# First modulation tiles in four slots, loaded as shift and scale pairs, and the narrow product placed inside the in-projection

## The edit

- The ring of the first 16 tiles has four slots: two more lie behind x in the space that the in-projection's output takes later. From the first in-projection tile on it is two slots again.
- The tiles come in the order 0, 8, 1, 9, ...: each pair is the shift and the scale of the same two chunks. Each pair is turned into bank 4 or 5 in alternation, and the loop of TensorE over pairs is unrolled.
- x is multiplied by the reciprocal root ahead of the modulation; VectorE then adds the bias and applies scale and shift to two chunks as each pair is turned.
- The narrow product is called at slot 4 of the in-projection (behind the first half of job 2), its copies by ScalarE follow job 2, and the S5 output product, which writes the same bank, waits for these copies. Its weights are loaded behind the first two in-projection tiles.

```diff
--- before.py
+++ after.py
@@ -128,6 +128,7 @@
         hT = at(HT, KC * T).rearrange("p (c t) -> p c t", t=T)
         ring_flat = [at(RING + s * KC * WT, KC * WT) for s in range(2)]
         ring = [at(RING + s * KC * WT, KC * WT).rearrange("p (c n) -> p c n", c=KC) for s in range(2)]
+        ada_ring = ring + [at(x, KC * WT).rearrange("p (c n) -> p c n", c=KC) for x in (ZF + KC * T, ZF + KC * T + KC * WT)]
         zF = at(ZF, Z_N * T).rearrange("p (c t) -> p c t", t=T)
         xT = at(ZF, KC * T).rearrange("p (c t) -> p c t", t=T)
         sq = at(GV, 2 * T).rearrange("p (b t) -> p b t", t=T)
@@ -325,6 +326,7 @@
 
         cond_in, x_in, small_in = sem("cond_in"), sem("x_in"), sem("small_in")
         ring_in = [sem(f"ring{s}_in") for s in range(2)]
+        ada_in = ring_in + [sem(f"ada{s}_in") for s in range(2, 4)]
         consts_made, masks_made = sem("consts_made"), sem("masks_made")
         silu_made, silu_clear = sem("silu_made"), sem("silu_clear")
         dve_step, act_step, pool_step = sem("dve_step"), sem("act_step"), sem("pool_step")
@@ -333,8 +335,7 @@
         mod1_made = sem("mod1_made")
         ada_made, ada_out, ada_turned = sem("ada_made"), sem("ada_out"), sem("ada_turned")
         prod_made, prod_out = sem("prod_made"), sem("prod_out")
-        wsmall_clear, wsmall_in, small_made, small_out = (sem("wsmall_clear"), sem("wsmall_in"), sem("small_made"),
-                                                          sem("small_out"))
+        wsmall_in, small_made, small_out = sem("wsmall_in"), sem("small_made"), sem("small_out")
         z_made, z_out = sem("z_made"), sem("z_out")
         gla_state_in, gla_stored = sem("gla_state_in"), sem("gla_stored")
         gla_lin, gla_ln, gla_dist, gla_exp, gla_kdec = (sem("gla_lin"), sem("gla_ln"), sem("gla_dist"),
@@ -447,9 +448,9 @@
         Y_Z, Y_ADA, Y_OUT, Y_END = 16, 16 + len(TILES), 48 + len(TILES), 56 + len(TILES)
 
         def ring_fills(y):
-            return 16 * (y // 2 + 1)
-
-        S5_TURN, S5_FIRST, GLA_LIN, GLA_TURN = 7, 17, 84, 94
+            return 16 * (Y_Z // 4 + (y - Y_Z) // 2 + 1)
+
+        SMALL, S5_TURN, S5_FIRST, GLA_LIN, GLA_TURN = 4, 7, 17, 84, 94
 
         def s5_slot(i):
             return 22 + 3 * i
@@ -485,11 +486,13 @@
                 return prod_made, 2 * (y - Y_OUT) + 2
 
             def load(y):
-                if y >= 2:
-                    sp.wait_ge(*spent(y - 2))
+                if y >= 4:
+                    sp.wait_ge(*spent(y - 4 if y < Y_Z + 2 else y - 2))
                 if y < Y_Z:
-                    w = a["w_ada"][y]
-                elif y < Y_ADA:
+                    w = a["w_ada"][y // 2 + 8 * (y % 2)].rearrange("p (c n) -> p c n", c=KC)
+                    sp.dma_start(ada_ring[y % 4], w).then_inc(ada_in[y % 4], 16)
+                    return
+                if y < Y_ADA:
                     kind, n = TILES[y - Y_Z]
                     w = a["w_f" if kind == "f" else "w_v"][n]
                 elif y < Y_OUT:
@@ -505,12 +508,12 @@
             sp.dma_start(xT, a["xT"]).then_inc(x_in, 16)
             for y in range(Y_Z):
                 load(y)
-            sp.wait_ge(wsmall_clear, 1)
+            load(Y_Z)
+            load(Y_Z + 1)
+            sp.wait_ge(consts_made, 4)
             for lo, n, dst in ((0, 16, 0), (16, 6, 32), (22, 6, 64)):
                 sp.dma_start(wsmall[:, :, dst:dst + n],
                              a["w_s"].rearrange("p (c n) -> p c n", c=KC)[:, :, lo:lo + n]).then_inc(wsmall_in, 16)
-            load(Y_Z)
-            load(Y_Z + 1)
             sp.wait_ge(s5_clear, 1)
             for k in range(2):
                 for g in range(2):
@@ -623,9 +626,8 @@
             step(pool.tensor_tensor(fold9[:, 0:NCOND], fold9[:, 0:NCOND], ident[:, 96:96 + NCOND], ALU.add))
             pool.iota(iota[:, :], [[1, P]], base=0, channel_multiplier=0,
                       allow_small_or_imprecise_dtypes=True).then_inc(consts_made, 1)
-            pool.memset(wsmall, 0.0).then_inc(wsmall_clear, 1)
-            pool.wait_ge(consts_made, 3)
-            pool.wait_ge(wsmall_clear, 1)
+            pool.memset(wsmall, 0.0).then_inc(consts_made, 1)
+            pool.wait_ge(consts_made, 4)
             step(pool.memset(gvT[TS:P, 4], 0.0))
             step(pool.memset(s_B[:, 0:2], 0.0))
             pool.memset(s_CT, 0.0).then_inc(s5_clear, 1)
@@ -812,13 +814,13 @@
             act.wait_ge(s5_ang, 1)
             act.activation(s_par[:, 4], s_par[:, 4], ACT.Sin).then_inc(s5_trig, 1)
             act.activation(s_par[:, 5], s_par[:, 5], ACT.Sin).then_inc(s5_trig, 1)
-            act.wait_ge(small_made, 1)
-            act.activation(rows[0:16, 0], PS[0:16, 3072:3072 + T], ACT.Copy).then_inc(small_out, 1)
-            act.activation(rows[0:HEADS, 1], PS[32:32 + HEADS, 3072:3072 + T], ACT.Identity,
-                           bias=gbias[:, 0:1]).then_inc(small_out, 1)
-            act.activation(rows[0:HEADS, 2], PS[64:64 + HEADS, 3072:3072 + T], ACT.Identity,
-                           bias=gbias[:, 1:2]).then_inc(small_out, 1)
-
+            def small_rows():
+                act.wait_ge(small_made, 1)
+                act.activation(rows[0:16, 0], PS[0:16, 3072:3072 + T], ACT.Copy).then_inc(small_out, 1)
+                act.activation(rows[0:HEADS, 1], PS[32:32 + HEADS, 3072:3072 + T], ACT.Identity,
+                               bias=gbias[:, 0:1]).then_inc(small_out, 1)
+                act.activation(rows[0:HEADS, 2], PS[64:64 + HEADS, 3072:3072 + T], ACT.Identity,
+                               bias=gbias[:, 1:2]).then_inc(small_out, 1)
 
             def s5_turned():
                 for k in range(2):
@@ -907,6 +909,8 @@
                         act.wait_ge(gla_stored, 96)
                         act.wait_ge(gla_kvs, 3)
                     job_out(job, u)
+                    if job == SMALL // 2:
+                        small_rows()
                     if job == (S5_TURN - 1) // 2:
                         s5_turned()
                     if job == (GLA_LIN - 1) // 2:
@@ -1166,18 +1170,24 @@
                 dve.wait_ge(root_made, n0 + 1)
                 step(dve.reciprocal(rstd[:, :], rstd[:, :]))
 
-            def modulated(hT, src, gain, shift, scale):
-
-                step(stt(sc9, mod[:, scale:scale + KC], 1.0,
-                         vec[:, gain:gain + KC].unsqueeze(2).broadcast_to([P, KC, NCOND]), ALU.add, ALU.mult))
-                step(tt(hT, src, rstd[:, :].unsqueeze(1).broadcast_to([P, KC, T]), ALU.mult))
-                for c in range(KC):
-                    ins = ts(hT[:, c, 0:TP], hT[:, c, 0:TP], sc9[:, c, 0:1], mod[:, shift + c, 0:1], ALU.mult, ALU.add)
-                step(ins)
-                hs = hT[:, :, TP:T].rearrange("p c (b t) -> p c b t", t=SLEN)
-                wide = [P, KC, NSEQ, SLEN]
-                step(tt(hs, hs, sc9[:, :, 1:NCOND].unsqueeze(3).broadcast_to(wide), ALU.mult))
-                return tt(hs, hs, mod[:, shift:shift + KC, 1:NCOND].unsqueeze(3).broadcast_to(wide), ALU.add)
+            def modulated_pair(i):
+
+                turned = bank(4 + i % 2, 0, 4 * NCOND).rearrange("p (k c n) -> p k c n", k=2, n=NCOND)
+                dve.wait_ge(ada_turned, 2 * i + 4)
+                for k, c0 in enumerate((2 * i, KC + 2 * i)):
+                    ins = tt(mod[:, c0:c0 + 2], turned[:, k],
+                             vec[:, V_BADA + c0:V_BADA + c0 + 2].unsqueeze(2).broadcast_to([P, 2, NCOND]), ALU.add)
+                ins.then_inc(mod1_made, 1)
+                dve.wait_ge(mod1_made, i + 1)
+                cs = slice(2 * i, 2 * i + 2)
+                step(stt(sc9[:, cs], mod[:, KC + 2 * i:KC + 2 * i + 2], 1.0,
+                         vec[:, V_NG1 + 2 * i:V_NG1 + 2 * i + 2].unsqueeze(2).broadcast_to([P, 2, NCOND]), ALU.add, ALU.mult))
+                for c in range(2 * i, 2 * i + 2):
+                    ts(hT[:, c, 0:TP], hT[:, c, 0:TP], sc9[:, c, 0:1], mod[:, c, 0:1], ALU.mult, ALU.add)
+                hs = hT[:, cs, TP:T].rearrange("p c (b t) -> p c b t", t=SLEN)
+                wide = [P, 2, NSEQ, SLEN]
+                step(tt(hs, hs, sc9[:, cs, 1:NCOND].unsqueeze(3).broadcast_to(wide), ALU.mult))
+                return tt(hs, hs, mod[:, cs, 1:NCOND].unsqueeze(3).broadcast_to(wide), ALU.add)
 
             def mix_low(c):
                 dve.wait_ge(mix_hi_made, MIX.index(c) + 1)
@@ -1197,9 +1207,10 @@
             dve.wait_ge(x_in, 16)
             dve.wait_ge(small_in, 48)
             inverse_root(0, 3)
-            ins = modulation(0, 32, bank(4, 0, 288), 16)
-            step(ins)
-            modulated(hT, xT, V_NG1, 0, 16).then_inc(norm_made, 1)
+            step(tt(hT, xT, rstd[:, :].unsqueeze(1).broadcast_to([P, KC, T]), ALU.mult))
+            for i in range(8):
+                ins = modulated_pair(i)
+            ins.then_inc(norm_made, 1)
             dve.wait_ge(norm_made, 1)
 
 
@@ -1887,7 +1898,7 @@
                     pe.wait_ge(ada_out, 16 + u - 1 + 3)
```

(38 more changed lines are left out.)

## The computation

```python
def _layer(x, c, st, p):
    ...
    mod = jax.nn.silu(c.astype(jnp.float32)) @ w_ada + b_ada
    sh1, sc1, g1, sh2, sc2, g2 = jnp.split(mod, 6, axis=-1)
    h = _rms(x, norm_gain[0]) * (1.0 + sc1[:, None]) + sh1[:, None]
    z = h @ w_in
    gq, gk, gv, gg, gr, mq, mk, mv, mo, mi, mf, su = _split_cols(z)
    o_gla, s_gla = _gla(gq, gk, gv, gg, gr, gla_w_gate_up, gla_b_gate, gla_gain, s_gla)
    o_ml, m_c, m_n, m_m = _mlstm(mq, mk, mv, mo, mi, mf, ml_b_i, ml_b_f, ml_gain, m_c, m_n, m_m)
    o_s5, h_re, h_im = _s5(su, s5_lre, s5_lim, s5_logdt, s5_bre, s5_bim, s5_cre, s5_cim, s5_d,
                           s5_wglu, s5_bglu, s5_gain, h_re, h_im)
    mix = jnp.concatenate([o_gla, o_ml, o_s5], axis=-1) @ w_out
    x = x + (g1[:, None] * mix).astype(x.dtype)
    ...
    x = x + (g2[:, None] * _peer(h, peer_wq, peer_keys, peer_u, peer_v)).astype(x.dtype)
```

## Baseline

| what | value |
|---|---|
| median of 3 runs | 4516.09 us (4503.62 to 4516.39) |
| profiled execution | 4507.63 us, its span 4505.9 us |
| PE busy | 4324.1 us, 96% of the span |
| DVE, ACT, POOL busy | 63%, 28%, 21% |
| mean granted TensorE clock | 0.961 |
| chain that ended last | PE 90%, DMA 5%, DVE 3%, POOL 1% |

### Profiler output for the unedited kernel

One profiled execution on the slowest core, in us unless ns is written; L12 is line 12 of the kernel. 1 busy time (PEld: TensorE's weight loads), 2 busy tenths in 40 slices (PEclk: granted clock), 3 DMA queues, 4 the chain that ended last, 5 costly groups with the idle time before them and its releaser, 6 DMA issues.

```text
span 4505.9 us, 70640 instructions
## 1 busy us (share of the span) xinstructions
PE 4324.1 (96%) x29748; PEld 3990.4 (89%) x29748; DVE 2855.8 (63%) x3862; ACT 1277.2 (28%) x1431; POOL 962.0 (21%) x619
## 2 busy tenths in 40 slices
PE   5799999999989889999999999999999999999997
PEld 3477777777669889999999999999999999999997
DVE  0479421321452342688888688887787788888886
ACT  1000100111121121343443444443333333333332
POOL 1000000001110000000000032225777455544430
PEclk8899999998779989999999999999999999999999
DMA  7311121214763212466666688889999999989984
GB/s 302 104 57 57 59 70 48 71 57 174 302 245 107 101 57 74 156 205 204 204 205 204 196 308 311 316 328 356 388 383 387 336 332 332 328 321 331 331 328 150
DMA packets 248780, 993.92 MB, mean 221 GB/s; under 512 B 42920, under 2 KB 127336, under 8 KB 168728
## 3 DMA queue, kind: packets, MB, share of 16 engines
q1 hardware_dynamic: 152376, 652.83, 41.1%
q0 software_dynamic: 48320, 279.88, 16.2%
q10 hardware_dynamic: 47904, 58.74, 3.6%
HBM read 917.71 MB, written 73.64 MB: 220 GB/s over the span
## 4 chain that ended last, share of the span: by engine, by line
PE 90%; DMA 5%; DVE 3%; POOL 1%; issue 0%; ACT 0%; SPq 0%; DVEq 0%; ACTq 0%; POOLq 0%
PE PS L2239 13%; PE PS L2240 13%; PE PS L2241 13%; PE PS L2109 12%; PE PS L2330 6%; PE PS L2329 6%; PE PS L2328 6%; PE PS L2112 5%; PE PS L1881 2%; DMA arena<-in_w_ada 2%; PE PS L2218 2%; PE PS L2219 2%; PE PS L2220 2%; PE PS L2302 1%; DMA arena<-in_peer_v 1%; PE PS L2193 1%
## 5 line engine op out<-in xcount | busy, mean ns | idle before, releaser
L2239 PE MATMUL PS<-h_hi,blk_hi 128*128 128x256 f32 (+1 forms) x4608 | 1376.2, 299 | 40.3 <-DVE h_lo L1622 31.6
L2240 PE MATMUL PS<-h_lo,blk_hi 128*128 128x256 f32 (+1 forms) x4608 | 1366.6, 297 | 0.0
L2241 PE MATMUL PS<-h_hi,blk_lo 128*128 128x256 f32 (+1 forms) x4608 | 1366.4, 297 | 0.0
L2239 PEld LDWEIGHTS PS<-h_hi,blk_hi 128*128 128x128 f32 x4608 | 877.4, 190 | 43.5 <-issue 21.6
L2240 PEld LDWEIGHTS PS<-h_lo,blk_hi 128*128 128x128 f32 x4608 | 877.9, 191 | 0.0
L2241 PEld LDWEIGHTS PS<-h_hi,blk_lo 128*128 128x128 f32 x4608 | 877.4, 190 | 0.0
L1628 DVE TENSOR_TENSOR blk_lo<-arena,blk_hi 128x2048 fp32r<-128x2048 f32 x272 | 623.2, 2291 | 267.8 <-ACT blk_hi L1018 266.4
L742 POOL DMA_INDIRECT arena<-in_peer_v,attw x256 | 476.6, 1862 | 826.3 <-DVE arena L1744 747.4
L2328 PE MATMUL PS<-co_hi,ev_hi 128*128 128x320 f32 x2048 | 634.8, 310 | 6.8 <-DVE ev_lo L1778 4.2
L2330 PE MATMUL PS<-co_hi,ev_lo 128*128 128x320 f32 x2048 | 634.2, 310 | 0.0
L2329 PE MATMUL PS<-co_lo,ev_hi 128*128 128x320 f32 x2048 | 634.2, 310 | 0.0
(11 more groups left out here) (437 smaller groups left out, 4750.4 us busy)
## 6 DMA issues: line engine op xcount, KB each, us to landing
arena<-in_peer_ut SPq DMA_DIRECT2D x256, 1024.0 KB, 5.4
arena<-in_peer_v SPq DMA_DIRECT2D x256, 512.0 KB, 7.4
arena<-in_w_ada SPq DMA_DIRECT2D x48, 2048.0 KB, 9.2
arena<-in_w_f SPq DMA_DIRECT2D x17, 2048.0 KB, 8.4
activation_scratch<-arena ACTq DMA_DIRECT2D x128, 160.0 KB, 5.8
gate_scratch<-arena ACTq DMA_DIRECT2D x10, 2048.0 KB, 14.2
arena<-activation_scratch SPq DMA_DIRECT2D x32, 640.0 KB, 9.0
arena<-gate_scratch SPq DMA_DIRECT2D x32, 640.0 KB, 11.8
```

The lines of the kernel that those rows point to most:

```text
L2239: mm(out, hi[:, c], h_part[0][:, c, cols], start=c == 0, stop=False)
L2240: mm(out, hi[:, c], h_part[1][:, c, cols], start=False, stop=False)
L2241: ins = mm(out, lo[:, c], h_part[0][:, c, cols], start=False, stop=c == KC - 1)
```

## Timing with the edit

Run time went down by 1.1%.

| | kernel before | changed kernel |
|---|---|---|
| median of the runs taken together | 4516.24 us (4 runs, 4503.62 to 4516.49) | 4459.92 us (4 runs, 4456.77 to 4464.01) |
| ratio, 95% interval | | 0.9885, 0.9868 to 0.9901 |
| profiled execution, its span | 4507.63 us, 4505.9 us | 4459.9 us, 4458.2 us |
| first in-projection product | 173.66 us | 109.23 us |
| first job behind the S5 transposes | 205.84 us | 159.74 us |

The changed kernel is faster by 1.15% (0.99% to 1.32%). The last row of the table is the first point at which both kernels have done exactly the same work: four jobs of the in-projection, the narrow product, and the transposes for S5. It comes 46.1 us earlier; the two profiled spans differ by 47.7 us.

What follows compares the result with a forecast made beforehand. In the first 174 us TensorE was taken to wait mostly for 2 MB tiles, then for VectorE. Savings of 25 us (loads), 17.5 (modulation) and 2 (ScalarE's copies), about 44 us, gave 4472 us, between 4455 and 4489.

Steps and rivals of the forecast that it cites:

- The loads: First 16 tiles: four slots load the last twelve at an estimated 400 GB/s, last landing near 102 us; 25 us saved.
- The modulation: VectorE's 20.6 us behind the last turned tile: root multiplication moves under the loads, about 3 us stay; 17.5 us saved.
- The narrow product: Moved into the in-projection, not removed: 15.7 us there instead of 21.1 ahead; only 2 us of ScalarE's copies saved.
- The place of the tile loads: Start of the in-projection: its first tile, queued right behind the last pair, should be there in time; no size given.
- the total: Whole kernel: about 44 us saved, 1.0%, giving 4472 us; faster 0.95, within 0.3% 0.03, slower 0.02.
- The strongest rival: In-projection: denser start keeps the clock at 1.2 GHz some 100 us, costing 50 us or more, 4530 us; slower 0.02.

## Afterwards

### Why the prediction was right

**The main cause.** The kernel before loaded the first 16 modulation tiles (2 MB each) through two slots, and the chain of waits went through these loads: from 40.5 to 127.3 us it consists of seven loads, 66.4 us together, and the products between them, 19.4 us. With four slots the next load is always waiting in the queue (from 45 us on), so the last tile's product started at 101.65 us instead of 127.29: 25.6 of the 46.1 us that the first stretch gained. With the ring alone cut back to two slots the changed kernel took 4481.6 us instead of 4459.9, and the point where all kernels have done the same work (the shared point: four in-projection jobs, the narrow product and the S5 transposes are done) came 23.9 us later; four slots alone in the kernel before brought that point 26.2 us earlier. The second cause is VectorE's tail behind the last tile, 20.6 us before and 2.1 after. With the modulation put back behind the last pair the tail was 20.4 us and the kernel took 4481.5 us.

**The loads: right, for a reason that held on its own.** The prediction took an estimated 400 GB/s for twelve tiles from 39 us on and a last landing near 102 us, 25 us saved. The product with the last tile started at 101.65 us. That the end came out within 1 us is in part luck: the rate was higher (428 GB/s), but the queue had to fill again at the start (344 GB/s from 40 to 45 us), and the two misses cancel: 25.2 MB at 428 GB/s are 58.8 us, and from 39.0 to 101.65 it took 62.6. What the prediction said of TensorE, that it mostly waits in the first 174 us, does not hold: in the kernel before it was busy 99.2 of them, and 51.9 of the 86.8 us from 40.53 to 127.29. The forecast does not hang on that, since the loads set the pace all the same. The gain has two parts. With two slots in the changed kernel the last product started 24.4 us later. With four slots but nothing fetched during the sum of squares the rate stayed at 429 GB/s and it started 10.1 us later (at the shared point 8.3 of 23.9 us). So about 10 us are the two tiles fetched early, and 14 are the rate, 345 against 428 GB/s, by one profile of each kernel. In the chain of the kernel before, each link of one load and one product stands for two tiles, since the load of a slot is issued only when the product with its tile is made:

```profile
106.66 8.38 DMA arena<-in_w_ada
...
115.17 3.68 PE PS L1881 x32
...
118.86 8.30 DMA arena<-in_w_ada
...
127.29 3.31 PE PS L1881 x32
```

What the rate hangs on can be read from the loads in flight, rate times the time from issue to landing, over 2.1 MB. With two slots, in the changed kernel with the ring cut back, a load landed 9.0 us after its issue (median of those issued from 45 to 95 us): 345 GB/s x 9.0 us are 1.5 loads. With four slots it was 17.1 us: 428 GB/s x 17.1 us are 3.5 loads. In both cases about half a load is missing from the number of slots, which is about the time in which a slot is being multiplied (2.0 to 3.7 us a product); out of two that leaves the queue short of work, out of four it does not. The DMA lines show it, of the kernel before and then of the changed one, over the same 50 us: share 0.89 at 341 GB/s, and 1.01 at 428.

```profile
45.00:95.00 50.00, 32.17 (x288) 16.22 (x288) 0.00 (x0) 3.07 (x8) 0.00 (x0) 0.66 0.89 341
```

```profile
45.00:95.00 50.00, 35.86 (x376) 19.51 (x368) 18.82 (x44) 4.22 (x11) 0.00 (x0) 0.76 1.01 428
```

A rate of 341 GB/s could have been taken for the limit of the memory, and then more slots would have been worth only the tiles fetched early. The Trainium skill, page "DMA: Bandwidth & Descriptors", section "Where 436 GB/s comes from", says that for HBM to SBUF transfers the memory side binds at about 358 GB/s for a core, and gives 435 GB/s as the ceiling of the ports; the Trainium skill's table of measured loads on that page, taken with the neighbouring core idle, has 425 GB/s at 16 MB, and the note under it ties about 358 GB/s to both cores streaming. This case's trace, with one core at work, ran at 428 to 431 GB/s: above the first figure, which is no bound here, and in agreement with the ceiling and the table.

**The modulation: right, 1 us too low.** Forecast: 17.5 us saved, of a tail of 20.6. Measured: 18.5. The last pair keeps 2.1 us, and the prediction had allowed 3. The root's multiplication, 9.76 us, ran from 42.52 us on under the loads and delayed nothing: from 45.44 us to the last product the chain of waits is loads and the products with them. With the modulation put back behind the last pair the shared point came 15.4 us later, of which 18.3 are the tail and -2.9 other differences, mostly the last product and turn at the higher clock.

**The narrow product: right, 1 us too low.** The prediction said that it is moved and not removed, costs 15.7 us inside the in-projection, and that only the wait for ScalarE's copies, about 2 us, is saved; the slow start after the idle stretch falls on the first jobs instead. Measured: 15.75 us inside the in-projection against 18.88 in front of it; the first two and a half jobs of the in-projection 22.19 us, where as many later take 19.60 at full clock, so the slow start cost 2.6 us there; the stretch to the shared point 2.8 us shorter. With the product put back ahead of the in-projection that stretch was 3.2 us longer and the kernel took 4462.7 us, no difference that the runs can tell. In the changed kernel the granted clock was 0.62 of full from 95 to 105 us, where TensorE was busy 6.51 of 10 us, and 0.50, that is 1.2 GHz, from 105 to 110 us, busy 2.87 of 5; the in-projection began at 109.23 us and ran without a gap, and from 115 to 215 us the clock was 1.00, that is 2.4 GHz. The Trainium skill, page "TensorE: Matmul & The Clock Gate", section "What's actually happening", says that throttled is the default and activity releases it; these stretches agree.

**The place of the tile loads: right, and it needed the order that the change gives them.** The prediction said that the first in-projection tile would be there in time behind the last pair. It was. With the small loads of the narrow product's weights ahead of it, SyncE's queue issued the tile only at 103.30 us and the in-projection began at 112.92 us instead of 109.23; VectorE had been done since 109.7.

**What the prediction had too small: the total.** It took 44 us from the median of before, 4516, and gave 4472 us; measured were 4460, 12 us less, inside the range. Only 2.1 us of this lie in the stretch that the change touches (46.1 against 44). The other 10 come from behind it, where the instructions are the same: in the two profiles that part differs by 1.6 us only, and the other 8.6 are the distance of the profiled run of before (4507.6 us) from its median. The term that was missed is this one: what the trace of one execution showed was subtracted from a median that this execution did not have. Over all three groups of runs the 18 times of before lie between 4502.2 and 4518.0 with a median of 4511.8, and the changed kernel is 51.9 us below that. All five kernels that were timed in several runs gained more than their shared point moved, by 1.3 to 10.2 us. Whether the change has a share in the 6 us that are left over 46.1, say by moving the stretches at a lower clock in the in-projection, is open: eight profiles had between 4293.3 and 4306.3 us behind the shared point, in no order that follows the edits. The interval of the measured ratio, 0.9868 to 0.9901, contains the 46.1 us of the stretch alone (1 - 46.1 / 4516 = 0.9898).

**The strongest rival, that a denser start leaves the clock at 1.2 GHz for 100 us of the in-projection, did not happen:** the granted clock was 1.00 from 115 to 215 us. The prediction's price for it does not quite add up: it says 50 us or more and 4530 us, but 50 us on its sum of 4472 us are 4522; 4530 takes 58.

### What to carry to other kernels

For a stretch that waits for weights, count the loads in flight (rate times time from issue to landing, over the size of one) before taking the rate for a limit; here 1.5 in flight gave 345 GB/s and 3.5 gave 428, and space that lies idle until a later stage uses it was enough for the slots (three slots were not run). Order the tiles so that what arrives last leaves only its own share of the work behind it: the tail fell from 20.6 us to 2.1. Work that is moved to another place on the engine that is full gives back only its waits (2.8 us here, of 21), and small transfers go behind the load that the next stage starts with.

### What the runs showed of the hardware that was not expected

- Two loads of 2 MB in turn kept the DMA engines at a busy share of 0.89 to 0.93 but moved only 341 to 345 GB/s, 80% of the 428 of the deeper ring: the share fell by a tenth, the rate by a fifth.
- The three small loads of the narrow weights, 0.2 MB in all, took SyncE's queue 16.6 to 18.5 us to issue in the six kernels with four slots, and 8.7 to 9.0 us in the two with two; the time from issue to landing of the 2 MB loads differed in the same way (17.1 and 9.0 us). While they and the S5 parameters behind them were moved the DMA engines were busy 0.53 to 0.95 of the time at 33 to 94 GB/s (111 to 123 us in the changed kernel).
- The product with the last tile took 1.93 us in three kernels and 3.31 to 3.64 in the five others, about the ratio of the two levels of the clock: enough to move the end of this stretch by 2 to 3 us from run to run.
